# Scores of small query tiles two pairs ahead, and a reordered sample part with column-tiled numerators

### What does this kernel compute?

```python
# mLSTM group, one chunk; for the sample group a chunk is its 4 tokens
b = jnp.cumsum(fc, axis=1)
log_d = jnp.where(tri, b[:, :, None, :] - b[:, None, :, :] + ic[:, None, :, :], NEG)
m_inter = b + m[:, None, :]
m_new = jnp.maximum(m_inter, jnp.max(log_d, axis=2))
w = jnp.einsum('bthd,bshd->btsh', qc, kc) * jnp.exp(log_d - m_new[:, :, None, :])
inter = jnp.exp(m_inter - m_new)
num = jnp.einsum('btsh,bshd->bthd', w, vc) + inter[..., None] * jnp.einsum('bhvk,bthk->bthv', C, qc)
nq = jnp.sum(w, axis=2) + inter * jnp.einsum('bhk,bthk->bth', n, qc)
h = num / jnp.maximum(jnp.abs(nq), jnp.exp(-m_new))[..., None]
C = decay[..., None, None] * C + jnp.einsum('bsh,bshv,bshk->bhvk', wk, vc, kc)
...
# sparse-attention group: three gated branches
s_c = jnp.einsum('bqhgd,bnhd->bqhgn', q, kv_c[:, :, 0]) * scale       # compressed keys
s_s = jnp.einsum('bqhgd,bqhsd->bqhgs', q_rot, ks) * scale              # selected blocks
s_w = jnp.einsum('bqhgd,bshd->bqhgs', q_rot, kv_win[:, :, 0]) * scale  # last 512 positions
return gates[..., 0:1] * o_c + gates[..., 1:2] * o_s + gates[..., 2:3] * o_w
...
# compressed keys and values of a sequence's cache: products of 16-row blocks with w_cmp
first = jnp.einsum('bnpchd,cpde->bnche', kb, w_cmp[:, :D_CMP])
second = jnp.einsum('bnpchd,cpde->bnche', kb, w_cmp[:, D_CMP:])
kv_c = first[:, :-1] + second[:, 1:] + bias
...
y = jnp.concatenate([h_m * silu(z_m), o_n * silu(z_n)], axis=-1) @ w_out
return x + rmsnorm(y, g_post)
```

### What was edited?

It has these parts. (1) For query tiles of up to 4 key blocks, TensorE makes the scores two pairs ahead in place of one, VectorE takes their maxima in that order, and ScalarE runs a pair's exponentials ahead of the copy of the turned weights. (2) In the sample part the product of C with the queries swaps its operands: before, C was the stationary operand, with 4 moving columns for each sequence; after, a block-diagonal tile of queries (32 columns for a sequence) is stationary and C moves, 128 columns, with four sequences in four column groups. The result is copied out and put back in the right order with a product against a selection constant, which also adds to the product of the weights and the values. (3) Sums on VectorE are placed ahead of parts of the gate arithmetic, one sort of GpSimd ahead of the rotation, and turns of a sequence's pages behind a head's products. (4) The last sequence's products are spread over other banks and placed earlier, and the loads of the last two blocks of w_out stand ahead of those of the prompt's rows in the sync queue.

```diff
...
+        qblk, num_s = MT[:, 128:384], MT[:, 384:512]
+        qdiag = MT[:, 128:416].rearrange("p (b x) -> p b x", x=NS + ST)[:, :, 0:ST]
...
         aux_bank = lambda i, part: 7 if i else (3, 3, 2, 7)[part]
+        cmp_bank = lambda q, c: (3, 6)[c] if q == SB else c
         pair_bank = lambda q, ch: (4 if q else 1) + ch % 2
...
+        def scored_by(p):
+            return min(p + 2 if p + 2 < NT * PAIRS and pair(p + 2)[4] <= 4 else p + 1, NT * PAIRS - 1)
...
             load_windows(0, (2, 3))
+            sp.wait_ge(cmp_done, 2 * SB + 1)
+            load_wo(6)
+            sp.wait_ge(cmp_done, 2 * (SB + 1))
+            load_wo(7)
...
                 sp.dma_start(xr[:, i, :], xf[i * P:(i + 1) * P, :]).then_inc(xr_in[i], 16)
-            sp.wait_ge(cmp_done, 2 * (SB + 1))
-            load_wo(6)
-            load_wo(7)
             for j in range(4):
...
             nc.gpsimd.memset(qbd_raw, 0.0)
+            nc.gpsimd.memset(qblk, 0.0)
             nc.gpsimd.memset(qbd_rot, 0.0).then_inc(f_zero, 1)
...
+            sort_sample(3)
             pool.wait_ge(us_in, 2 * 16)
...
-            for b in range(3, SB):
+            for b in range(4, SB):
                 sort_sample(b)
...
                 i = p // PAIRS
-                take_turned(p, 0)
+                early = p + 1 < NT * PAIRS and pair(p + 1)[4] <= 4
+                if not early:
+                    take_turned(p, 0)
                 if p + 1 < NT * PAIRS:
...
                         exps(p + 1, h)
+                if early:
+                    take_turned(p, 0)
                 take_turned(p, 1)
...
             take_sample(5, (2, 3))
+            take_sample(6, (0, 1))
             def load_wo(c):
...
+            def take_numerators(h):
+                act.wait_ge(num_done, h + 1)
+                nc.scalar.activation(num_s, bank(7)[:, 0:P], ACT.Copy).then_inc(f_act, 1)
...
                                          bank(2 + half).rearrange("p (b k) -> p b k", b=4), ACT.Copy).then_inc(ct_ready, 1)
-                take_sample(6 + h // 2, (2 * (h % 2), 2 * (h % 2) + 1))
                 if h == 0:
...
-            take_sample(8)
+                take_numerators(h)
+                take_sample(6 + (h + 1) // 2, (2 * ((h + 1) % 2), 2 * ((h + 1) % 2) + 1))
+            take_sample(8, (2, 3))
...
-                tmp = ctmp_k if q else ctmp
+                tmp, b = ctmp_k if q else ctmp, bank(cmp_bank(q, c))
                 dve.wait_ge(cb_ready, 1)
...
                     r, n = slice(h * ND, (h + 1) * ND), h * NCMP
-                    link(nc.vector.tensor_scalar(tmp[r, 0:NCMP - 1], bank(c)[ND:P, n + 1:n + NCMP], cb[ND:P, c:c + 1],
+                    link(nc.vector.tensor_scalar(tmp[r, 0:NCMP - 1], b[ND:P, n + 1:n + NCMP], cb[ND:P, c:c + 1],
                                                  None, op0=ALU.add))
-                    ins = nc.vector.tensor_tensor(out[r, n:n + NCMP - 1], bank(c)[0:ND, n:n + NCMP - 1],
+                    ins = nc.vector.tensor_tensor(out[r, n:n + NCMP - 1], b[0:ND, n:n + NCMP - 1],
                                                   tmp[r, 0:NCMP - 1], ALU.add)
...
-            for h in range(KVH):
-                max_of(0, h)
+            for p in range(2):
+                for h in range(KVH):
+                    max_of(p, h)
             for h in range(KVH):
...
                 if p + 1 < NT * PAIRS:
-                    for h in range(KVH):
-                        max_of(p + 1, h)
+                    for n in range(scored_by(p - 1) + 1 if p else 2, scored_by(p) + 1):
+                        for h in range(KVH):
+                            max_of(n, h)
                     if p % PAIRS == 1 and i:
...
             take_values(1, vc_all[0])
+            sum_sample(2, (0,))
             dve.wait_ge(f_act, 2)
...
                 link(tt(b4(b_s)[:, :, t], b4(b_s)[:, :, t - 1], b4(fl_s)[:, :, t], ALU.add))
+            sum_sample(2, (1,))
             for t in range(ST):
...
                 link(tt(b4(m_s)[:, :, t], b4(m_s)[:, :, t], b4(rows[:, 0, :])[:, :, t], ALU.max))
-            sum_sample(2)
             link(tt(a_s, rows[:, 0, :], b_s, ALU.subtract))
...
             link(tt(wts[0:NS, :], bank(7)[0:NS, 192:192 + P], ds_[0:NS, :], ALU.mult))
+            sum_sample(4, (1,))
             dve.wait_ge(f_pe, 4)
             tt(n_new[0:SB, :], n_new[0:SB, :], bank(3)[0:SB, :], ALU.add).then_inc(f_dve, 1)
-            sum_sample(4, (1,))
             take_values(4, vc_all[3])
...
+            def spread_queries(h):
+                if h:
+                    dve.wait_ge(num_done, h)
+                nc.vector.tensor_copy(qdiag, qis[:, h * NS:(h + 1) * NS].rearrange("p (b t) -> p b t", b=SB))
+            spread_queries(0)
             spread_keys(0)
...
                 if h + 1 < MH:
+                    spread_queries(h + 1)
                     spread_keys(h + 1)
...
             link(nc.vector.reciprocal(dens, dens))
-            link(nc.vector.tensor_copy(prods, bank(6)[:, 0:P]))
-            link(tt(prods, prods, bank(6)[:, P:2 * P], ALU.add))
-            link(stt(dens, prods, 0.25, dens, op0=ALU.mult, op1=ALU.mult))
+            link(stt(dens, bank(6)[:, 0:P], 0.25, dens, op0=ALU.mult, op1=ALU.mult))
             tt(am_s, hx(dens), gts, ALU.mult).then_inc(f_dve, 1)
...
-                if q:
+                if q == SB:
+                    pe.wait_ge(cn_ready, MH)
+                    pe.wait_ge(f_dve, 6)
+                elif q:
...
                     pe.wait_ge(cx_ready, 4 * q + 2 * c + 2)
-                    if c and q:
+                    if c and 0 < q < SB:
...
                     for s in range(8):
-                        ins = mm(bank(c)[:, 0:2 * NCMP], wc[:, c, s, :, :].rearrange("p f e -> p (f e)"), cx[:, c, :, s, :],
+                        ins = mm(bank(cmp_bank(q, c))[:, 0:2 * NCMP], wc[:, c, s, :, :].rearrange("p f e -> p (f e)"), cx[:, c, :, s, :],
                                  start=s == 0, stop=s == 7)
...
             aux(0, 3)
+            scores(1)
             for p in range(NT * PAIRS):
                 i = p // PAIRS
-                if p + 1 < NT * PAIRS:
-                    scores(p + 1)
+                for n in range(scored_by(p - 1) + 1 if p else 2, scored_by(p) + 1):
+                    scores(n)
                 turn_weights(p, 0)
...
+            turn_sample(6, (0, 1))
             turn_values(4)
+            def numerators(h):
+                pe.wait_ge(f_act, 6 + h)
+                x = bank(6)[:, h * NS:(h + 1) * NS]
+                mm(x, us_all[0:NS, 3, h * P:(h + 1) * P], wts[0:NS, h * NS:(h + 1) * NS], start=True, stop=False)
+                mm(x, num_s, s_col(S_SAME, NS), start=False, stop=True)
...
                         ins.then_inc(c_turned, 1)
-                turn_sample(6 + h // 2, (2 * (h % 2), 2 * (h % 2) + 1))
                 if h == 2:
...
                 ins.then_inc(cn_done, 1)
-                x = bank(6)[:, h * NS:]
-                mm(x[:, 0:NS], v[0:NS, :], wts[0:NS, h * NS:(h + 1) * NS], start=True, stop=True)
+                if h:
+                    numerators(h - 1)
                 for b in range(SB):
-                    ins = mm(x[:, P + b * ST:P + (b + 1) * ST], cts[h % 2][:, b, :],
-                             qis[:, h * NS + b * ST:h * NS + (b + 1) * ST], start=True, stop=True)
+                    ins = mm(bank(7)[b % 4 * NS:(b % 4 + 1) * NS, 0:P], qblk[:, b * NS:(b + 1) * NS], cts[h % 2][:, b, :],
+                             start=b < 4, stop=b >= 4)
                 ins.then_inc(num_done, 1)
-            pe.wait_ge(f_dve, 5)
+                turn_sample(6 + (h + 1) // 2, (2 * ((h + 1) % 2), 2 * ((h + 1) % 2) + 1))
+            numerators(MH - 1)
             mm(bank(7)[:, 0:P], ones_c[0:NS, :].to_broadcast([NS, P]), wts[0:NS, :], start=True, stop=False)
...
-            turn_sample(8, (0, 1))
             turn_values(6)
...
             sample_products(7, (1,))
+            sample_products(SB, (0,))
             turn_values(7)
-            sample_products(SB)
+            sample_products(SB, (1,))
...
```

### Where does the old version spend its time?

The page is one execution under the profiler, slowest core; times in us unless marked ns, Lnnn a source line. Parts: engine busy times, 40 slices in busy tenths (PEclk is TensorE's granted clock), DMA queues, the critical chain, the costliest instruction groups (busy, mean ns, idle before and its releaser), DMA issues.

```text
span 1072.9 us, 14761 instructions
## 1 busy us (share of the span) xinstructions
PE 1039.1 (97%) x5449; PEld 629.8 (59%) x5449; DVE 474.0 (44%) x1042; ACT 334.8 (31%) x816; POOL 69.3 (6%) x174
## 2 busy tenths in 40 slices
PE   6999999999999999999999999999999899899997
PEld 6766654444445555588675455666656788445443
DVE  5644451000112222232426887777776456353542
ACT  6321110000001111111104677666766532121121
POOL 1000000000000001112001010100200420000000
PEclk9999999999999999999999999999999999999999
DMA  8402020020403131152102300000020668533512
GB/s 297 206 2 79 0 79 1 14 87 4 78 1 101 20 90 51 35 129 60 52 1 64 94 2 1 2 2 1 8 73 1 167 174 238 162 118 107 169 40 84
DMA packets 83165, 77.49 MB, mean 72 GB/s; under 512 B 28354, under 2 KB 67566, under 8 KB 83030
## 3 DMA queue, kind: packets, MB, share of 16 engines
q1 hardware_dynamic: 71478, 61.82, 19.2%
q10 hardware_dynamic: 11616, 14.74, 4.8%
HBM read 66.59 MB, written 14.10 MB: 75 GB/s over the span
## 4 chain that ended last, share of the span: by engine, by line
PE 89%; DVE 3%; DMA 3%; ACT 2%; issue 2%; SPq 1%; POOL 1%; DVEq 0%; ACTq 0%; POOLq 0%
PE PS L2163 28%; PE PS L2156 16%; PE PS L2405 9%; PE PS L2219 7%; PE PS L2238 6%; PE PS L2251 6%; PE PS L2092 2%; PE PS L1963 1%; PE PS L2078 1%; PE PS L2225 1%; DMA WR<-in_w_out 1%; PE PS L2434 1%; PE PS L1975 1%; DMA out_s_C<-GM 1%; PE PS L2161 1%
## 5 line engine op out<-in xcount | busy, mean ns | idle before, releaser
L2163 PE MATMUL PS<-WR,XT 128*128 128x512 f32 (+1 forms) x768 | 306.9, 557 | 0.0
L2163 PEld LDWEIGHTS PS<-WR,XT 128*128 128x128 f32 x768 | 144.0, 190 | 147.7 <-issue 144.6
L2156 PE MATMUL PS<-XT,WR 128*128 128x352 f32 x576 | 172.7, 460 | 0.0
L2156 PEld LDWEIGHTS PS<-XT,WR 128*128 128x128 f32 x576 | 108.5, 190 | 58.9 <-issue 0.4
L1635 DVE TENSOR_REDUCE XT<-PS 128x1 f32<-128x640 f32 (+7 forms) x128 | 84.4, 701 | 27.7 <-PE PS L2225 27.2
L2219 PE MATMUL PS<-KTR,XT 64*128 64x512 f32 (+3 forms) x352 | 79.1, 507 | 0.4 <-ACT XT L1189 0.2
L1189 ACT ACTIVATE XT<-PS,XT 128x640 f32<-128x640 f32 (+7 forms) x96 | 66.8, 702 | 8.7 <-DVE XT L1635 8.6
L2238 PE MATMUL PS<-cst,XT 128*128 128x128 f32 x396 | 62.3, 281 | 4.3 <-DVE XT L1646 3.2
L2405 PE MATMUL PS<-WR,KT 128*128 128x512 f32 x128 | 61.7, 604 | 2.0 <-DMA WR<-in_w_out 2.0
L2405 PE MATMUL PS<-WR,QT 128*128 128x512 f32 x128 | 61.2, 599 | 0.0
L1646 DVE TENSOR_SCALAR XT<-XT,small 128x640 f32<-128x640 f32 (+7 forms) x96 | 53.8, 560 | 3.5
(11 more groups left out here) (470 smaller groups left out, 1226.4 us busy)
## 6 DMA issues: line engine op xcount, KB each, us to landing
WR<-in_w_in SPq DMA_DIRECT2D x24, 512.0 KB, 8.0
WR<-in_cache_kv_cmp SPq DMA_DIRECT2D x56, 128.0 KB, 2.5
MT<-row_factors ACTq DMA_DIRECT2D x16, 256.0 KB, 7.2
WR<-in_w_in SPq DMA_DIRECT2D x32, 128.0 KB, 3.2
QN<-in_cache_kv_win SPq DMA_DIRECT2D x8, 512.0 KB, 5.9
out_s_kv_win<-in_cache_kv_win SPq DMA_DIRECT2D x1, 4064.0 KB
out_y_prompt<-MT ACTq DMA_DIRECT2D x7, 512.0 KB, 2.9
XT<-in_x_prompt ACTq DMA_DIRECT2D x6, 512.0 KB, 4.2
```

Of the source, the lines that this page charges most:

```text
L2156: ins = mm(b[:, 0:THIRD], w[:, k, r // 3 * P:(r // 3 + 1) * P], xt[:, k, r % 3 * THIRD:(r % 3 + 1) * THIRD], **f)
L2163: ins = mm(b[:, 0:width], xt[:, k, r * P:(r + 1) * P], w[:, k, :], **f)
```

### What were the times without the change?

| what | value |
|---|---|
| median of 3 runs | 1069.85 us (1068.9 to 1069.88) |
| the profiled execution's own time | 1074.71 us |
| its span | 1072.9 us |
| TensorE (PE) busy | 1039.1 us, 97% |
| TensorE weight loads (PEld) busy | 629.8 us, 59% |
| VectorE (DVE) busy | 474.0 us, 44% |
| ScalarE (ACT) busy | 334.8 us, 31% |
| GpSimd (POOL) busy | 69.3 us, 6% |
| chain that ended last | PE 89%, DVE 3%, DMA 3%, ACT 2%, issue 2%, SPq 1%, POOL 1% |

### What did the forecast say?

The prediction took TensorE (97% busy) to bound the kernel and summed 5.5 + 1.8 + 1.6 + 0.6 - 2.5 + 3.1 = 10.1 us less, that is 1059.8 us, with a range of 1054.5 to 1065.5.

### Did it help?

The kernel after takes 1065.27 us (median of 5 runs, 1064.22 to 1066.01), the kernel before 1069.88 us beside it, so the medians are 4.6 us apart. The forecast was 10.1 us less. The time lies in the forecast's range, 0.2 us inside its upper end, and the gain is about half of what the sum gave (0.46 of it by the medians, 0.62 by the ratio).

What follows compares the result with a forecast made beforehand.

Steps and rivals of the forecast that it cites:

- The sample part: Sample part: 5.5 us from shorter products of C, 1.8, 1.6 and 0.6 from three waits, less 2.5 for the DMA queue.
- the brake: Sample part, DMA queue: 2.5 us taken off the gain for stores and pages that come no sooner.
- The column-tiled products: Sample part, products of C: four heads save 1.48 us each, 5.9 us, or 5.5 us after added selection products.
- the selection products: Sample part: these added products on TensorE give back an estimated 0.4 us of the saving on C.
- The waits that the reordering aimed at: Sample part: three TensorE waits, of 2.3, 3.3 and 2.0 us, to shrink by 1.8, 1.6 and 0.6 us.
- GpSimd's sort: Sample part: TensorE's 2.3 us wait for the sort behind GpSimd's rotation should go nearly whole, 1.8 us.
- VectorE's late sums: Sample part: half of TensorE's 3.3 us wait for these sums should go, 1.6 us.
- That for w_out: Sample part: TensorE's 2.0 us wait for this load shrinks little, 0.6 us, as TensorE now arrives earlier.
- The attention: First query tiles: scores a pair earlier save 3.1 us, half of TensorE's idle time and clock loss, as VectorE soon bounds.
- The feared loss: Sample part: each head's exposed state update idles TensorE and drops the clock, eating 10 us, ending at 1073; slower given 0.03.

### Why the forecast had the direction right and the size wrong

The change makes the kernel faster, by 4.6 us between the medians (1069.88 to 1065.27 us) and by 6.3 us by the ratio on record (0.9941, 0.9924 to 0.9959). The main cause is the attention part: with only the scores and maxima two pairs ahead and the exponentials ahead of the copies, the kernel before took 1067.46 us, a ratio of 0.9954 (0.994 to 0.9968), 4.9 us less. The sample part, from which the forecast took 7.0 of its 10.1 us, adds some 1.4 us by the difference of the ratios, no more than the intervals allow for nothing. There TensorE finishes earlier only to wait for cache pages, which come when the sync engine's queue gets to them.

- **The queue was named as the brake and taken at 2.5 us: this is the term that failed.** It was thought of as stores and pages that come no sooner, a fixed amount to take off. What binds is the order of work in the sync engine's queue: small outputs, stores of the state, page loads that need the stored state's place, and 16 page numbers read into registers ahead of them all. From the start of the sample part to the last page load it lasts 77.0 us before the change and 78.2 us after. With only those reads, 8.86 us, moved into the attention, and every transfer kept, the kernel after took 1060.12 us (ratio 0.9884, 0.9858 to 0.991), 6.1 us less. So these reads alone held back some 6 us. The queue's length is not fixed: it also waits for TensorE's turns of pages, for 7.7 us in a second profile of the kernel before, where it lasted 81.6 us, and for 2.1 us after the change. A faster TensorE shortens these waits first; what is left is the floor, and beyond it TensorE waits in its turn. The sum should have set the two lengths against each other, and not taken a fixed amount off.
- **The column-tiled products were taken at 5.5 us net, and TensorE's work fell by 3.5 us.** The saving of the tiling was put at 5.9 us and was 5.2: the eight products of a head went from 1.95 to 0.64 us in the trace, 7.8 to 2.6 us over four heads. The 0.4 us that the forecast took for eight tiled products from another place in the kernel were those of four: its row counts two instructions for each product. The Trainium skill, "TensorEngine Tiling (Array Packing)", section "Performance Considerations", names this swap of the stationary and the moving operand with column tiling for a short moving side; the trace agrees (7.8 to 2.6 us). The larger miss is the selection products, an estimated 0.4 us, which with the accumulation into them took 1.7. On the clock: with the old products put back in the kernel after, 1065.63 us and the same ratio of 0.9941, hence nothing that the intervals show; with the page numbers read early, 4.3 us between the old and the new products (ratios 0.9924 and 0.9884), of which some 3 us are left between runs at nearly full clock.
- **The waits that the reordering aimed at** shrank by more than was taken, but others came next. That for GpSimd's sort (2.3 us, taken at 1.8) went, and those for VectorE's late sums fell from 3.3 to 0.8 us (taken at 1.6). That for w_out (2.0 us, taken at 0.6) went too, but it varies between executions: in a second profile of the kernel before it was 0.2 us. The new waits are 1.7 us for the gate arithmetic and 3.7 us for the pages. Behind the latter the granted clock fell to 0.55 and 0.77 in two windows of 5 us, and the same work took 2.9 us longer than at full clock.
- **The attention was taken at 3.1 us and is worth 4.9** (3.4 to 6.4 by the interval). The reason given holds for the idle time: from 580 to 610 us it fell from 2.9 to 1.6 us, about half, as taken, and what is left waits for VectorE's scaling. By the lengths of the attention stage, with the loss to the clock taken out, this is worth some 2.3 us (261.3 and 261.9 us without the attention part, 259.1 to 259.4 with it). The rest is the clock, of which the sum took half of the 3.4 us of one profile: the two profiles of the kernel before lost 3.4 and 1.7 us to it, and of five profiles with the attention part three lost nothing and two lost 1.7 us. What brings the clock down in one execution and not in the next stays open.
- **The feared loss**, TensorE waiting in each head for the update of the state, which was to end at 1073 us, did not come: the only waits between the heads are two of 0.28 us, and the turns of the next sequence's pages, now behind a head's products, fill the rest of that time.

One more reading went astray. The profile of before was taken as that of a typical execution, but this execution took 1074.71 us, 4.8 us above the median of 1069.88. A loss to the clock or a wait for a transfer in such a profile is in part that execution's own. That the time came out inside the range at all, 0.2 us from its end, owes something to luck: the attention gave more than its term, where the sample part gave far less than its own.

### What carries over to other kernels?

Where one engine is made faster in a stage, lay the timelines of all queues that feed it over that stage, from a common start, and find which of them ends just behind it: its length, less its waits for the engine itself, is the floor, and it can be a queue that no row shows as a wait yet. In a DMA-issuing queue count the instructions that issue nothing, such as register reads, and move those that need no new data to a stage in which the queue idles. When an optimization shows nothing on the clock, put the old form back in both states of the suspected neighbour: the products of C showed nothing behind the late pages (0.9941 with the old and with the new ones) and 4.3 us once the pages came early (0.9924 and 0.9884), so they were hidden and not useless. And profile the same kernel twice before a loss to the clock goes into a sum.

### What did the runs show of the hardware that was not expected?

Reading 16 page numbers into the sync engine's registers took 8.86 us, 0.55 us for each, and 8.84 to 8.86 us in all five profiles that have this gap (two of the kernel before, the attention part alone, after, and after with the old products). Moving the reads away closed the gap to 0.04 us (870.35 to 870.39 us). In the profile after, eight page loads with numbers held in registers were issued in 4.06 and 4.47 us, 0.51 and 0.56 us for each.

The granted clock fell to the 1.2 GHz level behind a wait of 3.7 us and cost 2.9 us more, so that a wait on TensorE was worth nearly twice its own length. A wait does not always cost that: behind the same wait for GpSimd's sort the clock was 0.67 in one profile of the kernel before (2.3 us, then 855 to 860 us) and stayed at 1.00 in the other (2.2 us, then 850 to 870 us). And it fell without a wait: with the old products of C in the kernel after it was 0.68 from 890 to 900 us, where TensorE's row was full.

The Trainium skill, "Perfetto Trace Analysis", section "DMA Optimizations", says that balancing DMAs across the engines that can issue them may help where their issue is the bottleneck. The rows agree in so far as issues fill an estimated 60 of the queue's 78.2 us after the change (the sum of its rows); what was moved here were reads that issue nothing, and no run moved an issue to another engine.
